# A decoder layer on eight cores: norms of a chunk in two halves, attention's inputs loaded during the projections, the recurrence's constants sooner, the residual in its tail

### Which function is being tuned?

```python
h = rmsnorm(x, norm1_g)
qa, ka, va, qb, kb, vb, zc = split(h @ w_in)          # 1024 -> 3072 columns
oa = banded_attn(qa, ka, va, window=128, sink=a_sink)
ob = merged attention of qb over kb, vb with patterns (128,1), (512,4), (2048,16)
oc, s_fin = rwkv_mixer(zc, z_before, s0, w)           # S = S diag(w) + (S(-kk))(kk a)^T + v k^T
x = x + concat(oa, ob, oc) @ w_out
x = x + square(relu(rmsnorm(x, norm2_g) @ mlp_up)) @ mlp_down
y = rmsnorm(x, final_norm_g)                          # returned with new cache rows and states
```

### What does the change do?

1. **Norms.** `h_in` becomes two semaphores, one per half of a chunk. Norms 0 to 3 run in the unit i = 1 behind `join_2(q)`, norms 4 to 7 in the unit i = 2 behind `low_a(q+1)` and ahead of `join_6_7(q)`.
2. **A fourth home for weights.** The buffer of `ws1` becomes a fourth place, which unit 17 takes; units 18 and 19 take places 2 and 0. `load_wa(17)`, `(18)`, `(19)` are each issued one unit sooner and wait for the end of unit 13, 14 and 15.
3. **Attention's inputs ahead.** A new class `AheadInputs` keeps room on the other side of SBUF (the high slots of the data, `hh`, and `ws0` move there and are placed so that the direct units don't use the same columns). Its `load` issues 9 transfers at SP's unit 16, behind `load_wa(19)` and ahead of `store_direct(15)`: masks, identity, sinks, `ua`, `kb` and the sample's masks. The attention block no longer issues them; `far_mask_in` is gone.
4. **Constants of the recurrence sooner.** `shared.load` and `early.load` move from u = 3 to u = 2, ahead of `load_v(4)`.
5. **Residual in the tail of the recurrence.** x, the gains and the ones are loaded in the last segment, behind a wait for `mixed` of that segment and ahead of the stores of the inverse, into the buffer of z, which is free then; `output_and_mlp` no longer issues them.

```diff
+HIGH_PLACE = [0, 1, 4, 5, 2, 3, 6]
...
-        wa, ws, wh = [wa0, wa1, wa2], [ws0, ws1], [wh0, wh1]
+        wa, ws, wh = [wa0, wa1, wa2, ws1], [ws0, ws1], [wh0, wh1]
+        home = [q % 3 for q in range(NPS + 2)] + [3, 2, 0]
+        loads = lambda q: 16 * home[:q + 1].count(home[q])
...
             def load_wa(q):
                 if q == 2:
                     sp.wait_ge(v_done, NT)
-                elif q >= 3 and q - 3 < NPS:
+                elif 3 <= q < NPS + 2:
                     sp.wait_ge(p_done, NPR * (q - 2))
-                elif q >= 3:
-                    sp.wait_ge(direct_done, 2 * (q - 2 - NPS))
-                sp.dma_start(wa[q % 3][0][:, :], w_fm[q % PP if q < NPS else q - NPS + PP]).then_inc(wa_in[q % 3], 16)
+                elif q == NPS + 2:
+                    sp.wait_ge(p_done, NPR * (NPS - 1))
+                elif q == NPS + 3:
+                    sp.wait_ge(p_done, NPR * NPS)
+                elif q == NPS + 4:
+                    sp.wait_ge(direct_done, 2)
+                sp.dma_start(wa[home[q]][0][:, :], w_fm[q % PP if q < NPS else q - NPS + PP]).then_inc(wa_in[home[q]], 16)
...
-                    sp.dma_start(both(c)[:, ks, :], of[:, ks, :]).then_inc(h_in, 16)
+                    sp.dma_start(both(c)[:, ks, :], of[:, ks, :]).then_inc(h_in[h], 16)
...
             for q in range(NPQ):
-                if q and q + 2 < NPQ:
+                if 1 <= q <= NPS - 1:
                     load_wa(q + 2)
+                if NPS - 1 <= q <= NPS + 1:
+                    load_wa(q + 3)
+                if q == NPS + 1:
+                    ahead.load(sp)
                 if q > NPS:
                     store_direct(q - 1)
...
                 if c:
-                    dve.wait_ge(h_in, 32 * c)
+                    dve.wait_ge(h_in[k // KH], 16 * c)
...
                 if c + 1 < len(CHUNKS):
-                    for k in {1: range(KC)}.get(i, []):
+                    for k in {2: range(KH, KC)}.get(i, []):
                         norm(c + 1, k)
...
                 join_2(q)
+                if c + 1 < len(CHUNKS) and i == 1:
+                    for k in range(KH):
+                        norm(c + 1, k)
...
+class AheadInputs:
...
+    def load(self, sp):
+        for dst, src, loaded in self.parts:
+            sp.dma_start(dst, src).then_inc(loaded, 16)
...
             load_q(0)
             load_k(0)
-            sp.dma_start(mw[:, :, CK:], mask_w[:, :, CK:]).then_inc(consts_in, 16)
-            sp.dma_start(sink[:, :], sinks).then_inc(consts_in, 16)
-            sp.dma_start(idt[:, :], ident).then_inc(consts_in, 16)
             load_v(0)
-            sp.dma_start(mw[:, :, 0:CK], mask_w[:, :, 0:CK]).then_inc(far_mask_in, 16)
...
+                if u == 2:
+                    shared.load(sp)
+                    early.load(sp)
                 if u + 2 < PAIRS:
                     load_v(u + 2)
-                if u == PAIRS - 2:
-                    shared.load(sp)
-                    early.load(sp)
...
+    def load_x(self, sp):
+        x, g, f, on = self.sources
+        sp.dma_start(self.x, x).then_inc(self.x_in, 16)
+        for dst, src in ((self.g, g), (self.f, f), (self.on, on)):
+            sp.dma_start(dst, src).then_inc(self.c_in, 16)
...
+                if seg == NSEG - 1:
+                    V.wait(sp, "mixed", seg)
+                    late.load_x(sp)
...
-            sp.dma_start(x[:, :, :], xT[:, :, PAST:T]).then_inc(x_in, 16)
-            for dst, src in ((g, g2), (f, fg), (on, ones)):
-                sp.dma_start(dst[:, :], src).then_inc(c_in, 16)
             for u in range(EARLY_UNITS, UNITS):
                 load_w(u)
```

More of the change, by code:

```diff
@@ L125, with project @@
 WV_PARTS = 4
[L128 removed]
+def project(nc, outer, ahead, x_tile, x_new, x_chunk, x_last, g1, ones, ident, w_fm, w_v, projT, zseg, lateT, vtok):
     with ExitStack() as ctx:
@@ L521, in sums @@
             def sums(q):
-                a21, a11, a12, a22 = (wslot(wa[q % 3][0], i) for i in range(4))
+                a21, a11, a12, a22 = (wslot(wa[home[q]][0], i) for i in range(4))
                 s1, s2, s3, s4 = (wslot(ws[q % 2][0], i) for i in range(4))
-                pool.wait_ge(wa_in[q % 3], 16 * (q // 3 + 1))
+                pool.wait_ge(wa_in[home[q]], loads(q))
                 if q == 1:
@@ L611, in high_a @@
             def high_a(q):
-                act.wait_ge(wa_in[q % 3], 16 * (q // 3 + 1))
+                act.wait_ge(wa_in[home[q]], loads(q))
                 if q == 1:
@@ L922, with __init__, part, reserve @@
 Job = namedtuple("Job", "kind base scores turns")
+class AheadInputs:
+    def __init__(self, nc, outer, keys_b, unit_a, mask_b, mask_a, sink_a, mask_w, sinks, ident):
+        self.nc = nc
+        with ExitStack() as only:
+            high, low = self.reserve(only, outer, "ahead")
+        s = Scope(nc, None, outer)
+        self.parts, at = [], 0
+        def part(of, rows, n, src, loaded):
+            nonlocal at
+            ap = of[0:rows, at:at + n]
+            at += n
+            self.parts.append((ap, src, loaded))
+            return ap
+        self.keys_in, self.unit_in = s.sem("pa_keys_in"), s.sem("pa_unit_in")
+        self.sample_in, self.prompt_in = s.sem("pa_sample_in"), s.sem("pa_prompt_in")
+        self.mw = part(high, P, TQ * (CK + 2 * P), mask_w.rearrange("p t c -> p (t c)"), self.prompt_in).rearrange("p (t c) -> p t c", t=TQ)
+        self.idt = part(high, P, P, ident, self.prompt_in)
+        self.ua = part(high, P, A_WIN + 2 * P, unit_a, self.unit_in)
+        at = 0
+        self.kb = part(low, P, NTB * B_PAIRS * P, keys_b.rearrange("p c b k -> p (c b k)"), self.keys_in).rearrange("p (c b k) -> p c b k", c=NTB, b=B_PAIRS)
+        self.sink = part(low, P, 4, sinks, self.prompt_in)
+        self.mb = part(low, STRIP, NKC + NEW, mask_b, self.sample_in)
+        self.ma = part(low, STRIP, A_WIN + NEW, mask_a, self.sample_in)
+        self.ska = part(low, STRIP, 1, sink_a, self.sample_in)
+    def reserve(self, ctx, outer, name):
+        s = Scope(self.nc, ctx, outer, "right")
+        return s.sb(f"pa_{name}_high", [P, 4 * KH * P]), s.sb(f"pa_{name}_low", [P, 3 * PART])
+    def load(self, sp):
+        for dst, src, loaded in self.parts:
+            sp.dma_start(dst, src).then_inc(loaded, 16)
@@ L958, in __init__ @@
         self.c_in = s.sem("p3_c_in")
-        self.keys_in, self.values_in, self.unit_in = (s.sem(f"p3_{x}_in") for x in ("keys", "values", "unit"))
+        self.values_in = s.sem("p3_values_in")
+        self.keys_in, self.unit_in, self.masks_in = ahead.keys_in, ahead.unit_in, ahead.sample_in
         self.cleared = s.sem("p3_cleared")
@@ L3015, in rwkv_constants, with output_and_mlp @@
     return out
-def output_and_mlp(nc, outer, xT, late, weights, g2, fg, ones, yT):
+def output_and_mlp(nc, outer, late, weights, yT):
     N = NT_OWN
```

80 lines of the change are left out of this document (38 added, 42 removed).

### Where does the old version spend its time?

The page is one execution under the profiler, slowest core; times in us unless marked ns, Lnnn a source line. Parts: engine busy times, 40 slices in busy tenths (PEclk is TensorE's granted clock), DMA queues, the critical chain, the costliest instruction groups (busy, mean ns, idle before and its releaser), DMA issues. The chain is left out here.

```text
span 1085.3 us, 27163 instructions; the slowest of 8 cores (1063.2 to 1085.3 us)
## 1 busy us (share of the span) xinstructions
PE 908.7 (84%) x11465; PEld 833.1 (77%) x11465; DVE 640.5 (59%) x1004; ACT 454.4 (42%) x768; POOL 362.1 (33%) x448
## 2 busy tenths in 40 slices
PE   3888999959999884777568889887868699999996
PEld 3887799859999882435457778776767699999995
DVE  3479577876976213433657666778523566664443
ACT  4656324412523214531466455665411344443431
POOL 2777268656541002101155335534230002220000
PEclk9999999969999996887559799988988899999998
DMA  9262455654568927624021221121112445555552
GB/s 272 90 163 86 142 160 130 132 164 109 106 175 130 166 61 201 199 69 110 7 54 51 52 42 36 52 69 25 22 22 93 103 154 179 177 188 177 176 174 96
DMA packets 100903, 125.27 MB, mean 115 GB/s; under 512 B 54728, under 2 KB 82572, under 8 KB 96944
## 3 DMA queue, kind: packets, MB, share of 16 engines
q1 hardware_dynamic: 100784, 123.55, 43.1%
HBM read 103.36 MB, written 20.16 MB: 114 GB/s over the span
## 5 line engine op out<-in xcount | busy, mean ns | idle before, releaser
L393 PE MATMUL p_bank<-p_hh,p_wh 128*128 128x342 f32 (+1 forms) x500 | 168.7, 337 | 21.6 <-DVE p_stage L789 14.5
L394 PE MATMUL p_bank<-p_hl,p_wh 128*128 128x342 f32 (+1 forms) x500 | 166.4, 333 | 0.0
L393 PEld LDWEIGHTS p_bank<-p_hh,p_wh 128*128 128x128 f32 x500 | 99.2, 198 | 26.7 <-issue 15.1
L3192 DVE TENSOR_TENSOR l_first_w_low<-l_first_w,l_wh 128x1024 fp32r<-128x1024 f32 x54 | 66.5, 1233 | 65.1 <-ACT l_wh L3141 65.1
L394 PEld LDWEIGHTS p_bank<-p_hl,p_wh 128*128 128x128 f32 x500 | 99.6, 199 | 0.0
L395 PE MATMUL p_bank<-p_hh,p_wal 128*128 128x342 f32 (+1 forms) x260 | 87.5, 337 | 0.0
L3141 ACT ACTIVATE l_wh<-l_first_w 128x1024 fp32r<-128x1024 f32 x54 | 57.0, 1056 | 68.5 <-DMA l_first_w<-w_late 62.4
L395 PE MATMUL p_bank<-p_hh,p_wsl 128*128 128x342 f32 x240 | 78.8, 329 | 0.0
L3263 POOL TENSOR_TENSOR l_u<-l_u 128x260 f32<-128x260 f32 x32 | 24.2, 756 | 154.6 <-DVE l_u L3216 154.6
L3112 PE MATMUL l_bank<-l_h_high,l_wh 128*128 128x260 f32 x256 | 73.6, 287 | 0.6 <-DVE l_h_low L3206 0.6
L3112 PE MATMUL l_bank<-l_u_high,l_wh 128*128 128x260 f32 x256 | 73.6, 287 | 0.0
(11 more groups left out here) (428 smaller groups left out, 2601.1 us busy)
## 6 DMA issues: line engine op xcount, KB each, us to landing
l_first_w<-w_late SPq DMA_DIRECT2D x54, 512.0 KB, 3.9
p_war<-w_fm SPq DMA_DIRECT2D x20, 1024.0 KB, 7.7
l_wr<-w_late SPq DMA_DIRECT2D x18, 512.0 KB, 3.8
cp_z<-zseg SPq DMA_DIRECT2D x7, 899.5 KB, 5.4
p_rows<-x_chunk SPq DMA_DIRECT2D x4, 1368.0 KB, 11.2
zseg<-p_stage SPq DMA_DIRECT2D x35, 128.5 KB, 7.0
p_xr<-x_tile SPq DMA_DIRECT2D x8, 512.0 KB, 4.2
out_projT<-p_stage SPq DMA_DIRECT2D x9, 342.0 KB, 9.9
```

What stands on the lines that cost most here:

```text
L393: pe.matmul(out, wh_, mh, start=first, stop=False)
L394: pe.matmul(out, wh_, ml, start=False, stop=False)
L3192: dve.tensor_tensor(wl[u % NR], wr[u % NR], wh[u % NH][:, :, :].bitcast(F32), ALU.subtract).then_inc(w_low, 1)
```

### How fast was the old version?

| | us |
|---|---|
| median of 3 runs | 1088.26 |
| lowest, highest of them | 1082.02, 1111.12 |
| the profiled execution | 1087.44 |
| its span on core 7, the slowest | 1085.3 |
| spans of the eight cores | 1063.2 to 1085.3 |

### What happened to the run time?

The kernel now needs 1.1% less time.

The changed kernel takes 1074.21 us (median of 4 runs, 1069.98 to 1078.33), the kernel before 1087.76 us beside it: ratio 0.9891, 95% interval 0.9847 to 0.9935; the ratio leaves out one execution of the kernel before in the slow state (1111.12 us). The forecast was 1074, 0.988. The profiled execution took 1078.33 us.

The account below looks back on a forecast made before the run. No one engine bounds it all: TensorE is nearly full in projections and MLP, attention and recurrence are chains of short steps. 8.7 - 2.5 - 3.0 + 6.0 + 4.1 = 13.3 off 1087.4 gives 1074 us, range 1058 to 1088.

Parts of the forecast that it names:

- Third chunk: Norms, units 6 to 8: TensorE's 11.68 us hole goes, GpSimd's queue comes next; gain 8.7 us, bounds 5 to 12.
- Second chunk: Norms, units 1 to 3: almost no hole, GpSimd's queue starts later; loss 2.5 us, bounds gain 1.5 to loss 3.5.
- Last chunk: Norms of the last chunk: no mixes and no hole, so nothing gained or lost.
- Direct units: Unit 15's store waits behind 2.5 MB of inputs, delaying unit 19; loss 3.0 us, bounds gain 0.7 to loss 7.
- Attention: Attention block: shorter waits for identity, keys and k(3); gain 6.0 us, bounds 4 and 8.
- Constants: Recurrence constants issued sooner, during attention: no wait for them was listed, so worth nothing.
- Output: Output block's start: add_x(0) waits for the first unit's result instead of the transfer; gain 4.1 us, bounds 3 and 4.8.
- Free: Residual's load in the recurrence: four issues fall where SP only waits, costing nothing; if not covered, 2 us.
- The rival's 24 us at 105 GB/s: Direct units: inputs delay unit 15's store; 2.5 MB needing 24 us would eat the 13.3 us gain; chance 0.08.
- The whole hole: Norms: hole gone as a whole, GpSimd's queue not next; 27.5 us gained in all, 1060 us; chance 0.2.
- The clock: Dense stretches: fewer pauses lower TensorE's granted clock, leaving 2 us of the gain, 1085 us; chance 0.12.
- Norms cancel: Norms: third chunk's queue starts later; gain 5, loss 3.5, direct units 5; 1081 us; chance 0.15.

Follow-up runs that it names:

- norms_old_first: Changed kernel with the second chunk's eight norms back at their old place, other chunks in halves; ratio 0.9906 to the kernel before.
- ahead_behind: Changed kernel with attention's nine input transfers issued behind store_direct(15) instead of ahead of it; ratio 0.9875 to the kernel before.
- the first four experiments: One set: changed kernel unedited, with later residual load, with inputs behind unit 15's store, with second chunk's old norms; ratios 0.9877, 0.9956, 0.9875, 0.9906.
- after_again: The changed kernel once more, without any edit, timed against the kernel before; ratio 0.9877.

### Why the prediction held, and where its steps did not

The time, 1074.2, is the forecast's and the ratio's interval holds 0.988. The working was not right in all its terms, and that its sum met the time is luck: misses of about 2 us stood on both sides, and core 7, on which it was summed, fell by 22.4 us (1085.3 to 1062.9) while core 3 became the slowest. Step by step, by the means of the table:

- **Third chunk, forecast 8.7.** Mechanism right: the hole went, GpSimd's queue came next (25.57 of 26.00 us busy), and `low_a(10)` follows 27.5 us behind the first mix, against 27.1 and about 1. On core 7 it gained 10.7 (86.7 to 76.0), because the weights of unit 8 no longer came late (sums at 222.4, ended by TensorE) and the mix began at 234.5, not 236. But core 7 had the largest hole of all; the mean gain is 6.9. The step that failed is the sentence that "a gain there would hold for whichever core is the slowest": the pause stood on all cores, but it was 9.0 to 11.7 us in one execution and 5.8 to 10.0 in the other, and the stretch 77.8 to 86.7.
- **Second chunk, forecast 2.5 lost.** 1.9 on every core, undone by norms_old_first. Right.
- **Last chunk, "nothing".** Wrong by 2.1 us. "No hole" was read from the absence of a long piece; pieces of under 1 us were there, norms ahead of a join had their part in two of them, and 1.1 of the 2.1 us are idle time that went.
- **Direct units, forecast 3.0 lost.** The mechanism is as named (ACT's wait for `out_lateT`, the pause before unit 19, and ahead_behind takes it away), the size was 5.3. The terms that failed: first, the 4.47 us that I took as the kernel's own were absent in its second profile (67.5 against 72.7). So TensorE came to unit 19 without the pause before unit 18, on core 7 6.1 us sooner than forecast, and waited 5.63 us and not 3.7, although unit 15's store landed at 372.9, 384.8 on the old clock (low_a(14) starts 11.85 us sooner than before), and not at 388.9. Second, the transfer ahead of unit 13's stores, "which I let cost nothing": TensorE's pauses before unit 17 are 2.1 us in the mean over the cores of the first profile and 0.6 in the second. The rate was right: unit 19's weights landed at 360.09, keys and all 10.6 us behind them (10.7 forecast), at 230 GB/s. The rival's 24 us at 105 GB/s did not come. The bad bound was added up wrongly: at 150 GB/s 2.5 MB need 17.1 us, which by the forecast's own sum is a loss of 9.4 and not 7.
- **Attention, forecast 6.0.** First scores 1.9 to 2.0 us nearer (2.5 forecast), the sample's first product 3.5 in the mean and 5.1 on core 7 (5.0 forecast there, ended by the query copies as named), the whole 4.4. The wait for the keys was 4.63 us on core 7 and 2.6 to 4.8 on the others: once more the slowest core's row was above the mean.
- **Constants, 0.** Right.
- **Output, forecast 4.1.** 4.6, ended by TensorE. Right. **"Free"** for the residual's load in the recurrence was the clearest miss: I asked which engine waits for SP, and none does; the load itself stopped TensorE. Some 1.7 us, near the 2 that I had named as the price, but for SP's four issues.
- **The sum.** 13.3 against 8.3 in the mean over cores, yet 13 in the time. The time is that of the slowest core, and the change also drew the cores together: in the first four experiments' comparison the time stood 10.3 us above the mean span before and 6.9 after (1078.4 - 1068.1 and 1065.4 - 1058.5). That the hole's size differed from core to core before (77.8 to 86.7) and hardly after is in line with this; it is argued, not shown. So the forecast met the time by being summed on the worst core of one execution, not by the sizes of its terms.
- **Rivals.** The whole hole: on the norms' stretches no. The clock: it rose, 0.911 to 0.920 in the mean over the cores and runs of that comparison; that rival falls, and the MLP behind `add_x(0)` takes 223.8 us in the mean against 224.2. Norms cancel: no, 6.9 and 2.1 against 1.9.

On the store behind the inputs the Trainium skill (DMA: Bandwidth & Descriptors, Queues, rings and completion order) says that a DMA engine takes the descriptors of a ring in order; ahead_behind agrees, as the store's wait falls from 7.07 to 0.22 us on core 3 when it is issued first. The landings keep that order only roughly: on core 7 of the changed kernel the first transfer of the store, issued at 350.56, landed at 370.42, and the keys, issued at 348.22, at 370.72.

### What carries over to other kernels?

Take the same marks on every core, and in a second execution, before pricing a wait: a stall read on the slowest core is larger than the mean, and one of 4.5 us can be absent the next time. Means of a stretch show what an edit does there; whether the program gains takes several executions. A load that nobody waits for isn't free if it fills the DMA engines beside a dense stream of small instructions; give it long rows and place it where the engine waits anyway. When a hole is closed by reordering, do it chunk by chunk: where there was no hole, the same edit only delays the next queue.

### What did the runs show that was not expected?

A bulk load can stop TensorE, with neither data nor a semaphore between them. Within 18 us behind the last load of the diagonal blocks the stop is on all 8 cores of `after_again`, is absent where the load is elsewhere, and follows the load when it is moved. With 128 rows of 8.9 KB, which land in 5 to 7 us, it is 0.8 to 3.0 us, with 1,024 rows of 1,040 B in 10 to 14 us up to 9.1. The kernel before had such a stop too, 40 to 43 us behind the same mark on all cores of both profiles (1.7 to 4.8 us), while the late weights and `mixT` (2.2 MB, issued at 820.2 to 822.3) come in. Core 7 of the kernel before:

```profile
829.49 0.48 PE L2427 MATMUL cp_ring<-cp_GA,cp_WU 64*64 64x64 f32 x4 [3.73 <-issue]
```

```profile
q1 hardware_dynamic: 1344, 1.11, 81.7%
q14 instruction: 1, 0.01, 0.2%
...
q8 instruction: 1, 0.02, 5.7%
...
785.11 0.92 PE L2384 MATMUL cp_ring<-rw_id,cp_be 64*64 64x64 f32 x24 [9.09 <-issue]
```

Behind the load no transfer of q8, 16 KB each and otherwise some 4 us apart, comes for 12 us; the next ends at 783.56, and TensorE goes on 1.55 us later, between two matmuls of one step (20 behind it, 24 ahead), where the program has no wait. In the tails of all 14 profiles and all cores, the 272 idle pieces of over 1 us ahead of a matmul with no wait of its own all end 1.2 to 1.6 us behind the end of a transfer of q8; the 114 ahead of one with a wait end 1.5 to 10.1 us behind. So TensorE waits for its own instructions, which come late between the load's rows: the traces show it, though no run changes these transfers alone. The label "issue" does not tell such a stop by itself: the wait for the inverse (6.30 us on core 7 of the kernel before) carries it too.

The same bytes land twice as fast in long rows: 1,112 KB in 6.3 us against 1,040 KB in 12.0 on core 7. On that the Trainium skill (DMA: Bandwidth & Descriptors, Why small descriptors are slow (HBM only)) says that each packet and each descriptor carries a fixed overhead; the direction agrees, but by its figures (3 cycles beside 33 beats, 32 B beside 1,040) an estimate is some 12%, and the rows show a factor of two; the measurement decides.
